# Down weights of expert pairs 1 to 7 issued by ScalarE instead of SyncE, in a two-layer decoder trunk with a mixture of experts

### Which function is being tuned?

```python
y = jnp.zeros_like(xt)                       # xt: 256 tokens x 1024, float32
for e in range(N_EXPERTS):                   # 16 experts
    hdn = jax.nn.silu(xt @ w_gate[e]) * (xt @ w_up[e])    # 1024 x 512 each
    y = y + gates[:, e:e + 1] * (hdn @ w_down[e])         # 512 x 1024
```

### Which lines change?

SP no longer issues the down weights of pairs 1 to 7 (those of pair 0 stay with it). ACT issues them, pair p + 1's four DMAs in one go right behind its second copy of pair p's down product, which has waited for `down_done`. There is no separate wait for the halfway point any more. ACT's loop over pairs 1 to 6 becomes straight code, since the DMA's source address changes from pair to pair.

```diff
-            def load_next_down(l, p):
-
-                sp.wait_ge(down_halfway, turn(l, p - 1))
-                load_down(l, p, (0,))
-                sp.wait_ge(down_done, turn(l, p - 1, 2, 1))
-                load_down(l, p, (1,))
...
                     load_next_gate(l, 2, False)
                     load_next_up(l, 1)
                     load_up_after(l, 2, False)
-                    load_next_down(l, 1)
...
                     for p in range(4, 6):
                         odd_next = p % 2 == 0
                         load_next_up(l, p)
                         load_next_gate(l, p + 1, odd_next)
-                        load_next_down(l, p)
                         load_up_after(l, p + 1, odd_next)
 
                     load_next_up(l, 6)
-                    load_next_down(l, 6)
                     load_next_gate(l, 7, True)
                     load_up_after(l, 7, True)
                     load_next_up(l, 7)
-                    load_next_down(l, 7)
...
+            def load_down(l, p):
+
+                for part in range(2):
+                    k = slice(2 * part, 2 * part + 2)
+                    for j in range(2):
+                        full = second_full[j] if part else slot_full[ring_at(l, 2, j)]
+                        act.dma_start(tall(ring[:, ring_at(l, 2, j), :])[:, k, :],
+                                      moe_w_down[l, 2 * p + j].rearrange("(p k) n -> p k n", p=P)[:, k, :]).then_inc(full, 16)
...
                                              ACTF.Copy, scale=gslot).then_inc(high_out, 1)
+                    if not last(p):
+                        load_down(l, p + 1)
...
-                with act.Fori(0, BATCHES - 1) as q:
+                for q in range(BATCHES - 1):
                     pair(2 * q + 1, True, q)
                     pair(2 * q + 2, False, q + 1)
```

More of the change, by code:

```diff
@@ L763, in _ @@
                     load_up_after(l, 3, True)
-                    load_next_down(l, 2)
                     load_next_gate(l, 4, False)
@@ L768, in _ @@
                     load_up_after(l, 4, False)
-                    load_next_down(l, 3)
                     for p in range(4, 6):
```

### What does the profiler show before the change?

One profiled execution on the slowest core, in us unless ns is written; L12 is line 12 of the kernel. 1 busy time (PEld: TensorE's weight loads), 2 busy tenths in 40 slices (PEclk: granted clock), 3 DMA queues, 4 the chain that ended last, 5 costly groups with the idle time before them and its releaser, 6 DMA issues.

```text
span 1002.2 us, 13807 instructions
## 1 busy us (share of the span) xinstructions
PE 952.6 (95%) x5566; PEld 641.0 (64%) x5566; DVE 453.1 (45%) x789; ACT 273.6 (27%) x421; POOL 32.8 (3%) x51
## 2 busy tenths in 40 slices
PE   7999999999999999999998999999998999999984
PEld 7999985599956734343433899999855343445331
DVE  4775673545344333232322776775355322323216
ACT  4554336234312211111111433433312111111100
POOL 2100400000000000000000000000000000000000
PEclk9999999999999899999999999999999999999998
DMA  9955002353447499999999974408267899999991
GB/s 343 341 210 210 2 2 92 142 202 133 158 182 311 171 413 425 417 423 424 419 425 411 389 275 169 168 28 329 107 266 321 329 425 418 422 427 418 423 404 45
DMA packets 72107, 281.03 MB, mean 280 GB/s; under 512 B 6605, under 2 KB 7029, under 8 KB 51573
## 3 DMA queue, kind: packets, MB, share of 16 engines
q1 hardware_dynamic: 69808, 273.88, 69.3%
q10 hardware_dynamic: 2244, 6.38, 1.6%
HBM read 279.20 MB, written 1.05 MB: 280 GB/s over the span
## 4 chain that ended last, share of the span: by engine, by line
PE 78%; DMA 7%; DVE 6%; SPq 3%; ACT 3%; issue 2%; POOL 0%; DVEq 0%; ACTq 0%
PE ps L1804 37%; PE ps L1919 18%; PE ps L1928 9%; DMA ring<-in_moe_w_down 6%; PE ps L1810 3%; PE ps L1815 3%; PE ps L2285 2%; PE ps L2272 2%; DVE ring_low L1652 1%; SPq L682 1%; SPq L649 1%; SPq L659 1%; PE ps L1873 1%; PE ps L1874 1%; PE ps L1875 1%
## 5 line engine op out<-in xcount | busy, mean ns | idle before, releaser
L1804 PE MATMUL ps<-split 128*128 128x256 f32 x1312 | 237.9, 284 | 0.6 <-DVE ring_low L1652 0.6
L1804 PEld LDWEIGHTS ps<-split 128*128 128x128 f32 x1312 | 203.2, 190 | 1.9 <-DVE ring_low L1652 0.9
L1919 PE MATMUL ps<-ring,hT 128*64 128x512 f32 x640 | 169.5, 596 | 0.0
L1804 PE MATMUL ps<-split,ring_low 128*128 128x256 f32 x496 | 140.4, 283 | 0.0
L1652 DVE TENSOR_TENSOR ring_low<-ring,split 128x2048 fp32r<-128x2048 f32 x45 | 103.2, 2297 | 53.5 <-ACT split L1163 53.5
L1928 PE MATMUL ps<-ring,arena 128*64 128x512 f32 x512 | 114.3, 596 | 6.9 <-DMA ring<-in_moe_w_down 5.1
L1919 PE MATMUL ps<-arena,hT 128*64 128x512 f32 x384 | 113.4, 597 | 5.1 <-issue 5.1
L1163 ACT ACTIVATE split<-ring 128x2048 fp32r<-128x2048 f32 x45 | 85.7, 1910 | 75.8 <-PE ps L1804 49.9
L1315 DVE TENSOR_TENSOR arena<-arena,ps 128x512 f32<-128x512 f32 x16 | 17.2, 1075 | 194.2 <-PE ps L1919 194.2
L1919 PEld LDWEIGHTS ps<-ring,hT 128*64 128x64 f32 x640 | 57.0, 138 | 69.4 <-issue 69.2
L1804 PEld LDWEIGHTS ps<-split,ring_low 128*128 128x128 f32 x496 | 94.6, 191 | 0.0
(11 more groups left out here) (280 smaller groups left out, 1182.2 us busy)
## 6 DMA issues: line engine op xcount, KB each, us to landing
ring<-in_moe_w_down SPq DMA_DIRECT2D x64, 1024.0 KB, 16.4
ring<-in_moe_w_up SPq DMA_DIRECT2D x48, 1024.0 KB, 16.8
ring<-in_moe_w_gate SPq DMA_DIRECT2D x64, 512.0 KB, 15.1
arena<-in_moe_w_gate SPq DMA_DIRECT2D x32, 1024.0 KB, 17.0
ring<-in_xa_w_kv SPq DMA_DIRECT2D x8, 2048.0 KB, 9.3
arena<-in_moe_w_up SPq DMA_DIRECT2D x16, 1024.0 KB, 20.8
ring<-in_ab_w_in SPq DMA_DIRECT2D x6, 2048.0 KB, 16.4
ring<-in_sc_w_in SPq DMA_DIRECT2D x6, 2048.0 KB, 22.2
```

The costliest lines, as they stand in the source:

```text
L1804: ins = M(dst, a, b, start=i == 0, stop=i == len(pairs) - 1)
L1919: ins = M(b[r, :], xgT[:, k, o + j * SLOTS:o + (j + 1) * SLOTS], w[j][:, k, :], start=k == 0, stop=k == KD - 1)
```

### What were the times without the change?

| what | value |
|---|---|
| median of 3 runs | 1003.78 us (997.4 to 1004.21) |
| the profiled execution's own time | 1003.74 us |
| its span in the trace | 1002.2 us |
| mean granted clock of PE | 0.988 of full speed |
| PE busy | 952.6 us, 95% of the span |
| PE line L1919 (gate and up products) | 169.5 + 113.4 us |
| PE line L1928 (down products) | 114.3 us |
| read from HBM | 279.20 MB |
| mixture of experts in layer 0, layer 1 | from about 344 to 550 us, from about 777 to 986 us |

### What happened to the run time?

Run time went up by 1.2%.

The changed kernel took **1016.7 us** (median of 4 runs, 1009.43 to 1018.31) against 1002.24 us before (4 runs, 997.4 to 1004.21): a ratio of 1.012, 95% interval 1.0089 to 1.0151. The forecast was 1015.5. Run once more beside other kernels it gave 1021.15 against 999.71, ratio 1.0194 (1.0141 to 1.0247). The change costs 12 to 21 us, by the ratios and by the medians. The profiled execution has a span of 1016.4 us, 14.2 more than before.

A forecast was written before the change was run, and what follows sets the result against it. The prediction took the weights' stream through the full DMA engines as the bound, with PE keeping up within a few us. It summed 1003.74 + 6.2 (layer 0) + 5.6 (layer 1) = 1015.5 us, range 1003 to 1027.

The forecast's parts named there:

- Nothing on SP, nothing on ACT: SP's two waits ahead of each down load removed, four issues added on ACT, its loop unrolled: each costed at nothing.
- When the issues go out: On ACT, all four down loads go out from D + 0.74, where D is the end of a down product.
- The share: With both queues full, ACT's down loads get half the DMA bandwidth, 212 GB/s, packets going one for one.
- Landing: The last of ACT's four down loads lands 24.0 us after the down product's end (D), the first half at D + 14.1.
- Where PE waits: Middle of the down product in pairs 4 and 6, both layers: second half 3.7 us late, 7.4 us a layer.
- The gap near 369 us: After pair 0's early loads the DMA engines run dry, about 2.5 us in layer 0 and 1.5 us in layer 1.
- The wait on up weights in pair 7: Pair 7's down weights overtake its up weights: in layer 0 these come 4.7 us later, the other half 1.5 us more.
- The clock: Lower granted clock on PE after long waits, outside the sum: +7.6 to +11 us if four to six waits do this.
- rival 3: More PE waits and a lower clock behind them, 1023 to 1027 us; chance 0.2.
- Rival 1: One stream, only issued elsewhere: late issue of down weights alone counts, 4.3 us a layer, 1012.3 us; chance 0.2.
- Rival 2: Down weights jump SP's short queue, land at D + 14.1 and PE's down waits vanish: 998.5 to 993.4 us; chance 0.15.
- even pairs have too little time: Down product's second half is needed at D + 20.3 in even pairs, D + 23.7 in odd; the load lands at D + 24.0.

### Why the prediction came out as it did

Time, direction and size were right: 1015.5 forecast, 1016.7 measured. Its main step held. Two others missed and nearly cancelled, so that the closeness of the number is in part luck.

- *Nothing on SP, nothing on ACT*: right. ACT's silu is never late, the loop costs nothing (0.9991).
- *When the issues go out*: the forecast had them behind the end of the copy, D + 0.74. The trace has the first at 446.21, beside the copy that runs from 446.20: the DMA issue doesn't wait for the copy to end. The forecast was 0.7 us too late here. The rows (those of the timeline):

```profile
446.20 0.69 ACT L941 ACTIVATE outp_parts<-ps,arena 128x512 fp32r<-128x512 f32 x1 [0.97 <-PE ps L1926]
446.21 1.78 ACTq L910 DMA_DIRECT2D ring<-in_moe_w_down  x4
```

- *The share*: right, 435 packets to 435. *Landing* was forecast at D + 24.0 and measured at D + 23.9. ACT's first packets came at 449.69, 3.5 us after issue as forecast, and the four loads then took 20.3 us instead of 19.8, so the slower transfer and the earlier issue cancel.
- *Where PE waits*: right for pairs 4 and 6 in both layers, four waits up to 3.6 us against 3.7. The smaller ones in pairs 2 and 3 were put at nothing; they bring the total to 15.9 against 14.8.
- *The gap near 369 us*: wrong. The step took 3.5 us for ACT's first bytes from a case in which SP's queue was full. With SP's queue nearly empty they come sooner. In the changed kernel ACT's first issue of pair 0 is at 366.07, and q10 moves 15 packets between 367 and 368:

```profile
q10 hardware_dynamic: 15, 0.12, 53.1%
q1 hardware_dynamic: 34, 0.20, 49.2%
```

Its first packet is at 367.05, 1.0 us after the issue, and the engines did not run dry (columns of the earlier trace rows):

```profile
367.00:368.00 1.00, 1.00 (x8) 1.00 1.02 328
368.00:369.00 1.00, 1.00 (x8) 1.00 0.94 377
369.00:370.00 1.00, 1.00 (x8) 1.00 0.98 385
```

- *The wait on up weights in pair 7*, forecast at 4.7 + 1.5 us in layer 0: it isn't there in either layer. This is the step that failed most. The overtaking itself is real: with pair 7 alone on ACT's queue, the same arithmetic gave 7.7 us and 7.9 were measured. But in the change PE reaches pair 7 later than the step assumed: counted from the start of the stage, layer 0's pair 6 ended 11.7 us later than before, where the step had 5.5. Of that, 4.3 us are the slow clock (5.35 + 6.25 - 2 x 3.65), which the sum had left out. So the two misses hang together. The last two up loads of pair 7 landed at 531.97 and 534.46, and its down weights were issued only at 533.07, with their first bytes some 3.5 us behind, so they overtook nothing (SP's loads, as the earlier trace rows):

```profile
L671 SPq DMA_DIRECT2D ring<-in_moe_w_up x2: 328/328/328, 513.1 to 516.5; - x2
...
DMA to landing us min/median/max: 17.9/18.4/18.9
```

- *The clock*: left out of the sum and put into rival 3 at 7.6 to 11 us; it came at +7.0.
- *The balance*: the forecast's +11.8 was +9.6 of down waits (against those that they replace) and +2.2 for the gap and pair 7's up loads. Measured are +10.7, -3.9 and +7.0 for the clock. The up loads came out 6.1 us below the forecast and the clock 7.0 above, so the total was right by two terms that were wrong. The base moved too: the sum starts from 1003.74, and the kernel before measured 1002.24.
- *Rival 1* (late issue only, 1012.3): 1006.6 measured by itself, a third to a half of its price. *Rival 2* (down weights jump the queue, waits go) came true for the down weights when their upper rows went early, and brought no time, since the up weights paid.
- What the prediction thought of as the cause, *even pairs have too little time*, is true of the change and not general. Odd pairs alone cost as much. The general form is that 4.2 MB pushed in out of turn delay some load with a window of about 20 us, and the loads of pair 3, which has such a window, already flew 18.0 and 20.1 us before the change.

The Trainium skill, page "DMA: Bandwidth & Descriptors", section "Queues, rings and completion order", has each DMA engine take turns between queues packet by packet; the equal counts above agree. What that page of the Trainium skill says in its section "Issuing engines are not separate DMA queues", that a second issuing engine saves only issue time, holds for bandwidth (from 360 to 520 us the engines moved 422 GB/s before and 421 after), but the order in which bytes arrive did change, and that cost 12 to 21 us here.

### What carries over to other kernels?

Where the DMA engines are full for a long stretch, one queue filled in order of need is a schedule, and a second queue is a priority: it gives its loads half the bandwidth and takes it from everything that waits in the first. Before moving loads to another queue, list for each buffer the window from free to needed, and the flight that its load has now; if both are about equal, there is nothing to take from. And after an idle wait of a few us on PE, look at the granted clock too: behind waits of about 3.6 us it cost 1.3 to 2.7 us more in seven of eight cases here.

### What was not expected of the hardware?

- A DMA issued behind an activation in ACT's stream, without a semaphore between them, started 0.01 us after it, at 446.21, while the activation took 0.69.
- ACT's first bytes came about 3.5 us after issue with SP's queue full (446.21 to 449.69) and 1.0 us after issue with it nearly empty (366.07 to 367.05).
- Of the four waits of about 3.6 us in the change, all were followed by a lower granted clock in one execution (0.52 to 0.72 on average over the 6 us that hold most of the work behind) and three of four in the other. Of waits of 2.6 us ahead of pair 7's up product, one of two was in the kernel before (the up product took 7.09 and 8.78 us), one of two with ACT's loop written out, and both with SP issuing late. That is part of why the two stages of the kernel before differ by 4 us.
